# Odd layer: gate products ahead of the next queries, one late logarithm and exponential load for keys, queries and output

**Profile.** One profiled execution on the slowest core, in us unless ns is written; L12 is line 12 of the kernel. 1 busy time (PEld: TensorE's weight loads), 2 busy tenths in 40 slices (PEclk: granted clock), 3 DMA queues, 4 the chain that ended last, 5 costly groups with the idle time before them and its releaser, 6 DMA issues.

```text
span 2726.9 us, 32824 instructions
## 1 busy us (share of the span) xinstructions
PE 2598.2 (95%) x12094; PEld 2035.6 (75%) x12094; DVE 1604.0 (59%) x2701; ACT 1034.1 (38%) x1599; POOL 1146.9 (42%) x1447
## 2 busy tenths in 40 slices
PE   8999988999999988999999899998999997999998
PEld 6888867888888666777777678886887765766666
DVE  4644665767667633444434455554988975366666
ACT  3222343434343333333333232224344656344442
POOL 4665532333333243333333356664554423433331
PEclk9999998999999999999999999999999998999999
DMA  3333321112221122222122223222232111321211
GB/s 125 99 100 99 95 64 43 57 60 62 62 62 45 57 72 62 64 71 64 63 69 66 70 78 95 91 93 94 89 97 78 60 41 54 100 62 55 63 55 39
DMA packets 57112, 196.10 MB, mean 72 GB/s; under 512 B 6416, under 2 KB 8976, under 8 KB 56976
## 3 DMA queue, kind: packets, MB, share of 16 engines
q1 hardware_dynamic: 55824, 192.90, 22.6%
q10 hardware_dynamic: 1152, 1.38, 0.2%
HBM read 192.16 MB, written 2.10 MB: 71 GB/s over the span
## 4 chain that ended last, share of the span: by engine, by line
PE 86%; DVE 9%; ACT 3%; issue 2%; DMA 1%; SPq 0%; DVEq 0%; ACTq 0%
PE psum L311 23%; PE psum L313 22%; PE psum L312 22%; PE psum L1743 3%; PE psum L2427 1%; PE psum L2397 1%; DVE psum L885 1%; PE psum L424 1%; PE psum L2862 1%; PE psum L1749 1%; PE psum L2400 1%; PE psum L2421 1%; PE psum L1131 1%; PE psum L2839 1%; PE psum L2711 1%
## 5 line engine op out<-in xcount | busy, mean ns | idle before, releaser
L292 POOL TENSOR_TENSOR wlo<-raw,whi 128x256 fp32r<-128x256 f32 x1436 | 1146.4, 831 | 1546.5 <-ACT whi L277 1546.1
L311 PE MATMUL psum<-xh,whi 128*128 128x512 f32 x1832 | 769.8, 420 | 14.3 <-DVE xl L405 7.6
L313 PE MATMUL psum<-xh,wlo 128*128 128x512 f32 x1832 | 718.9, 392 | 0.0
L312 PE MATMUL psum<-xl,whi 128*128 128x512 f32 x1832 | 718.1, 392 | 0.0
L277 ACT ACTIVATE whi<-raw 128x1024 fp32r<-128x1024 f32 (+1 forms) x367 | 378.6, 1036 | 817.3 <-PE psum L313 817.3
L311 PEld LDWEIGHTS psum<-xh,whi 128*128 128x128 f32 x1832 | 346.9, 189 | 99.0 <-issue 32.4
L312 PEld LDWEIGHTS psum<-xl,whi 128*128 128x128 f32 x1832 | 347.2, 190 | 76.5 <-issue 13.7
L313 PEld LDWEIGHTS psum<-xh,wlo 128*128 128x128 f32 x1832 | 345.9, 189 | 76.0
L483 DVE TENSOR_TENSOR xT<-psum,xT 128x512 f32<-128x512 f32 x248 | 167.4, 687 | 208.8 <-PE psum L313 208.6
L311 PE MATMUL psum<-pool_yh,whi 128*128 128x512 f32 x256 | 102.5, 400 | 0.0
L312 PE MATMUL psum<-pool_yl,whi 128*128 128x512 f32 x256 | 101.7, 397 | 0.0
(11 more groups left out here) (540 smaller groups left out, 4481.4 us busy)
## 6 DMA issues: line engine op xcount, KB each, us to landing
raw<-weights_dram SPq DMA_DIRECT2D x335, 512.0 KB, 3.6
raw<-weights_dram SPq DMA_DIRECT2D x32, 384.0 KB, 3.1
xin<-x_dram SPq DMA_DIRECT2D x4, 512.0 KB, 6.8
out_dram<-y SPq DMA_DIRECT2D x4, 512.0 KB, 2.6
g_masks<-gdn_masks_dram ACTq DMA_DIRECT2D x1, 384.0 KB, 4.1
par<-params_dram SPq DMA_DIRECT2D x1, 326.5 KB, 2.9
mwork<-positions_dram ACTq DMA_DIRECT2D x1, 256.0 KB, 2.8
o_pT<-positions_dram ACTq DMA_DIRECT2D x1, 256.0 KB, 2.9
```

The lines of the kernel that those rows point to most:

```text
L292: last = pool.tensor_tensor(wlo[:, q, part], raw[:, q, part], whi[:, q, part].bitcast(F32), ALU.subtract)
L311: pe.matmul(gbank(b), whi[:, q, c:c + P], h, start=k == 0, stop=False)
L312: pe.matmul(gbank(b), whi[:, q, c:c + P], l, start=False, stop=False)
L313: done = pe.matmul(gbank(b), wlo[:, q, c:c + P], h, start=False, stop=k == nk - 1)
```

**Starting point.**

| | before |
|---|---|
| median time | 2728.07 us |
| the profiled execution: time | 2728.77 us |
| the profiled execution: span | 2726.9 us |
| granted TensorE clock, mean | 0.982 |
| TensorE busy in the span | 2598.2 us (95%) |
| first sum of the odd layer starts at | 2396.24 us |
| first scores of turn 0, 1, 2, 3 start at | 2420.02, 2492.92, 2565.82, 2638.72 us |
| one turn of 0 to 2: length, TensorE busy | 72.90, 68.76 us |
| ahead of the turns, ScalarE: exponential of the lambdas ends | 2396.10 us |
| logarithm of one key tile (128x512), ScalarE | 0.69 us |
| copy of one weight tile to the high part, ScalarE | 1.06 us |
| take of one product tile, VectorE | 0.69 us |

**Computes.**

```python
def odd_layer(x, positions, layer_idx, norm_w, w_in, q_norm_w, k_norm_w,
              lq1, lk1, lq2, lk2, subln_w, w_out):
    bsz, s, _ = x.shape
    lam_init = 0.8 - 0.6 * math.exp(-0.3 * layer_idx)
    hn = rmsnorm_2(x, norm_w)
    proj = hn @ w_in
    q, k, v, gate = jnp.split(proj, 4, axis=-1)
    q = rmsnorm_2(q.reshape(bsz, s, DIFF_HEADS, 2, DIFF_DK), q_norm_w)
    k = rmsnorm_2(k.reshape(bsz, s, DIFF_HEADS, 2, DIFF_DK), k_norm_w)
    q = partial_rotary(q, positions)
    k = partial_rotary(k, positions)
    v = v.reshape(bsz, s, DIFF_HEADS, DIFF_DV)
    f32 = jnp.float32
    lam = (jnp.exp(jnp.sum(lq1.astype(f32) * lk1.astype(f32)))
           - jnp.exp(jnp.sum(lq2.astype(f32) * lk2.astype(f32))) + lam_init)
    o = diff_attention(q, k, v, lam)
    o = rmsnorm_2(o, subln_w) * (1.0 - lam_init)
    o = o.reshape(bsz, s, D_ATTN) * jax.nn.silu(gate)
    return x + o.astype(x.dtype) @ w_out
```

**Patch.** The weight tiles of the turns are ordered keys, gates, queries, values in place of keys, queries, gates, values. The square of the queries, their sums and their logarithm come later in a turn, ahead of the last rotation product; ScalarE applies the gates' silu right behind the exponentials of the scores, and does the logarithms of keys, queries and output before one set of exponentials. The product of a key with its factor becomes a step of its own, `k_factor`, after the output is scaled. The queries' cosine product gets a buffer of its own, `qc`. The first sum ahead of the turns waits for its mask's load alone. The diff, whole but for context lines:

```diff
--- before.py
+++ after.py
@@ -2601,6 +2601,7 @@
             xq = sb("o_xq", [P, 4, SEQ])
             rr = sb("o_rr", [P, 4, SEQ])
             rk = sb("o_rk", [P, 2, SEQ])
+            qc = sb("o_qc", [P, 2, SEQ])
             qr = sb("o_qr", [P, 2, SEQ])
             kn = sb("o_kn", [P, 2, SEQ])
             vT = sb("o_vT", [P, 2, SEQ])
@@ -2628,13 +2629,13 @@
                 return 6 + 8 * i
 
             def kq_at(i, x):
-                return x if i == 0 else turn_at(i - 1) + x
+                return x if i == 0 else turn_at(i - 1) + x + (2 if x >= 2 else 0)
 
             def v_at(i, d):
                 return 4 + d if i == 0 else turn_at(i - 1) + 6 + d
 
             def gate_at(i, d):
-                return turn_at(i) + (4 if i < PAIRS - 1 else 0) + d
+                return turn_at(i) + (2 if i < PAIRS - 1 else 0) + d
 
             def out_at(i, m):
                 return S, 0, (32 + 2 * i if i < PAIRS - 1 else 38) + m // 4, m % 4
@@ -2687,13 +2688,13 @@
                 if i:
                     pe.wait_ge(*(ae.of(f"{i} ln 0") if x else ve.of(f"{i - 1} v 1")))
                 else:
-                    pe.wait_ge(*ab.at("exp"))
+                    pe.wait_ge(pos_in, 32)
                 pe.matmul(prep_bank(i, f"sum {x}"), halves, rr[:, x, :], start=True, stop=True)\
                   .then_inc(*te.done(f"{i} sum {x}"))
 
             def q_sums(pe, i):
                 pe.wait_ge(*ae.of(f"{i} square 3"))
-                pe.wait_ge(*(ae.of(f"{i} ln 1") if i else ab.at("exp")))
+                pe.wait_ge(*(ve.of(f"{i} sin 2") if i else ab.at("exp")))
                 for y in range(2 * NCH):
                     hd, t = y // NCH, y % NCH
                     last = pe.matmul(prep_bank(i, "sums q")[:, 2 * y:2 * y + 2], rr[:, 2 + hd, t * P:(t + 1) * P],
@@ -2702,7 +2703,8 @@
 
             def turn_product(pe, i, x):
                 if i:
-                    pe.wait_ge(*(ve.of(f"{i} sin {x - 1}") if x else ae.of(f"{i} ln q")))
+                    pe.wait_ge(*(ae.of(f"{i} ln 1") if x == 0 else ae.of(f"{i} ln q") if x == 3 else
+                                 ve.of(f"{i} sin {x - 1}")))
                 else:
                     pe.wait_ge(*(ae.of(f"{i} ln {x}") if x < 2 else ae.of(f"{i} ln q") if x == 2 else
                                  ve.of(f"{i} sin 0")))
@@ -2714,7 +2716,7 @@
             def square(act, i, x):
                 act.wait_ge(*free(kq_at(i, x)))
                 if i:
-                    act.wait_ge(*ve.of(f"{i - 1} rope {x}"))
+                    act.wait_ge(*(ve.of(f"{i - 1} normed {x}") if x < 2 else te.of(f"{i - 1} sums q")))
                 act.activation(rr[:, x, :], xq[:, x, :], ACT.Square).then_inc(*ae.done(f"{i} square {x}"))
 
             def ln_k(act, i, x):
@@ -2740,26 +2742,29 @@
                 act.activation(srq[:, :], srq[:, :], ACT.Exp, scale=-0.5).then_inc(*ae.done(f"{i} 1/rms q"))
 
             def cos(dve, i, x):
-                dve.wait_ge(*te.of(f"{i} sum {x}" if x < 2 else f"{i} sums q"))
+                if x < 2:
+                    dve.wait_ge(*te.of(f"{i} sum {x}"))
                 dve.wait_ge(*free(kq_at(i, x)))
-                dve.scalar_tensor_tensor(out=rr[:, x, :], in0=xq[:, x, :], scalar=(wk, wq)[x // 2], in1=cosT[:, :],
+                dve.scalar_tensor_tensor(out=rr[:, x, :] if x < 2 else qc[:, x - 2, :], in0=xq[:, x, :],
+                                         scalar=(wk, wq)[x // 2], in1=cosT[:, :],
                                          op0=ALU.mult, op1=ALU.mult).then_inc(*ve.done(f"{i} cos {x}"))
 
             def sin(dve, i, x):
                 dve.wait_ge(*te.of(f"{i} turned {x}"))
+                dve.wait_ge(*ae.of(f"{i} square {x}"))
                 dve.wait_ge(*ve.of(f"{i} cos {x}"))
                 dve.tensor_tensor(xq[:, x, :], prep_bank(i, f"turn {x}"), sinT[:, :], ALU.mult)\
                    .then_inc(*ve.done(f"{i} sin {x}"))
                 if i:
                     dve.wait_ge(*te.of(f"{i - 1} scores 15"))
                 dve.wait_ge(*ve.of(f"{i} sin {x}"))
-                dve.tensor_tensor(rr[:, x, :] if x < 2 else qr[:, x - 2, :], rr[:, x, :], xq[:, x, :], ALU.add)\
-                   .then_inc(*ve.done(f"{i} rope {x}"))
-                if x < 2:
-                    dve.wait_ge(*ae.of(f"{i} 1/rms {x}"))
-                    dve.wait_ge(*ve.of(f"{i} rope {x}"))
-                    dve.tensor_tensor(kn[:, x, :], rr[:, x, :], rk[:, x, :], ALU.mult)\
-                       .then_inc(*ve.done(f"{i} normed {x}"))
+                dst, src = (rr[:, x, :], rr[:, x, :]) if x < 2 else (qr[:, x - 2, :], qc[:, x - 2, :])
+                dve.tensor_tensor(dst, src, xq[:, x, :], ALU.add).then_inc(*ve.done(f"{i} rope {x}"))
+
+            def k_factor(dve, i, x):
+                dve.wait_ge(*ae.of(f"{i} 1/rms {x}"))
+                dve.wait_ge(*ve.of(f"{i} rope {x}"))
+                dve.tensor_tensor(kn[:, x, :], rr[:, x, :], rk[:, x, :], ALU.mult).then_inc(*ve.done(f"{i} normed {x}"))
 
             def negate(dve, i):
                 dve.wait_ge(*ae.of(f"{i} 1/rms q"))
@@ -2783,13 +2788,16 @@
 
             def takes(dve, i):
                 if i < PAIRS - 1:
-                    for x in range(4):
+                    for x in range(2):
                         take(dve, kq_at(i + 1, x), xq[:, x, :])
                         yield
                 for d in range(2):
                     take(dve, gate_at(i, d), gs[:, d, :])
                     yield
                 if i < PAIRS - 1:
+                    for x in range(2, 4):
+                        take(dve, kq_at(i + 1, x), xq[:, x, :])
+                        yield
                     for d in range(2):
                         take(dve, v_at(i + 1, d), vT[:, d, :])
                         yield
@@ -2869,28 +2877,32 @@
                 v_transposes()
                 more(1)
                 p_transposes(0, (2, 3))
+                more(1)
                 if not last_turn:
                     k_sum(pe, i + 1, 0)
+                o_products(0)
                 more(1)
-                o_products(0)
                 if not last_turn:
                     k_sum(pe, i + 1, 1)
-                more(1)
                 p_transposes(1, (0, 1))
-                if not last_turn:
-                    q_sums(pe, i + 1)
                 more(1)
                 p_transposes(1, (2, 3))
                 if not last_turn:
                     turn_product(pe, i + 1, 0)
-                more(2)
+                more(1)
                 o_products(1)
-                for x in range(1, 4):
-                    if not last_turn:
-                        turn_product(pe, i + 1, x)
+                more(1)
+                if last_turn:
+                    more(7)
+                else:
+                    turn_product(pe, i + 1, 1)
                     more(2)
-                if last_turn:
+                    turn_product(pe, i + 1, 2)
                     more(1)
+                    q_sums(pe, i + 1)
+                    more(1)
+                    turn_product(pe, i + 1, 3)
+                    more(2)
                 for hd in range(2):
                     o_transposes(hd)
                     if last_turn:
@@ -2924,11 +2936,11 @@
                                    accum_out=rs[:, x:x + 1]).then_inc(*ae.done(f"{i} exp {x}"))
                     if x in (4, 8, 12):
                         hi_after(act, S, 0, first + x // 4 - 1, True)
-                    if x in (6, 10, 14) and not last_turn:
+                    if x in (6, 10) and not last_turn:
                         square(act, i + 1, (x - 6) // 4)
                 hi_after(act, S, 0, first + 3, True)
+                silu_gates(act, i)
                 if last_turn:
-                    silu_gates(act, i)
                     o_rows(0)
                     hi_after(act, S, 0, 34, True)
                     o_squares(0)
@@ -2936,24 +2948,25 @@
                     o_squares(1)
                     hi_after(act, S, 0, 35, True)
                 else:
-                    square(act, i + 1, 3)
                     ln_k(act, i + 1, 0)
+                    o_rows(0)
                     ln_k(act, i + 1, 1)
-                    o_rows(0)
-                    ln_q(act, i + 1)
                     hi_after(act, S, 0, first + 4, True)
-                    exp_kq(act, i + 1)
+                    square(act, i + 1, 2)
                     o_squares(0)
                     o_rows(1)
+                    o_squares(1)
                     hi_after(act, S, 0, first + 5, True)
-                    silu_gates(act, i)
-                    o_squares(1)
+                    square(act, i + 1, 3)
+                    ln_q(act, i + 1)
                 act.wait_ge(*ae.of(f"{i} o square 1 3"))
                 if i:
                     act.wait_ge(*ve.of(f"{i - 1} o scaled 1"))
                 act.activation(orn[:, :], oss[:, :], ACT.Ln, scale=1.0 / P, bias=bias[:, 0:1]).then_inc(*ae.done(f"{i} o ln"))
```

(20 more changed lines are left out.)

**Forecast.** The prediction took TensorE to bound the odd layer, and summed 2728.1 us less 4.5 at the layer's start and 7.2 in three turns to 2716.4 us, range 2711.5 to 2722.0.

**Outcome.** About level: a run takes 0.46% less time than it did.

The changed kernel takes 2716.66 us (median of 6 runs, 2715.11 to 2719.59); the kernel before, run beside it, 2729.20 us (6 runs, 2727.74 to 2731.80). The ratio is 0.9954, with a 95% interval from 0.9941 to 0.9967: faster by 12.5 us.

The account below looks back on a forecast made before the run.

Parts of the forecast that it names:

- 4.5: Start of the odd layer: about 4.5 us left of a possible 8.6 us gain.
- 7.2: Three turns of the odd layer: 2.4 us less in each, 7.2 us in all.
- 6.1 us of wait: Start of the odd layer: TensorE's first sum waits 6.1 us for the exponential of the lambdas; this goes.
- 2.5 of clock: Start of the odd layer: the granted clock of 0.56 for 6.8 us after the stop costs about 2.5 us.
- 3 for the new wait: Start of the odd layer: TensorE, there at 2397.4, waits 3 us for the queries' sums, which start near 2400.4.
- 1.4 for the key factors: Start of the odd layer: VectorE multiplies keys by factors after the last rotation, holding the first scores about 1.4 us more.
- a gain of 2 us in place of 4.5: Start of the odd layer: about 2 us left if the clock falls in the new 3 us wait too.
- the chain of late query sums, logarithm and last rotation through the one shared bank: Turns, strongest other way: this chain stops TensorE for 6 us a turn, giving 2734.4 us; no chance of its own stated.
- 2.4 us a turn: Each turn: waits of 1.0 us at the first sum and 1.4 us at the third rotation go.
- The 1.5 us ahead of the output's transposes: In the turns: this 1.5 us wait stays, as scaling still follows the take of the first values.
- the vanished table loads: ScalarE in the turns: two loads of 1.28 us a turn vanish but lie off the path.
- 1.05 us per factor: Start of the odd layer: VectorE's product of each key with its factor takes 1.05 us, after the last rotation.

**Why the prediction came out.**

The main cause of the 12.5 us is three waits of TensorE. At the start of the layer one of 6.14 us gives way to one of 2.86 us, which was worth 4.35 us with the clock behind it; in each of three turns waits of 0.96 and 1.38 us vanish, which was worth 8.49 us in all. With only the wait of the layer's first sum changed, to its mask's load in place of the exponential of the lambdas, the start of the layer was 4.50 us shorter and the kernel took 2725.8 us against 2730.9. With only two moves in the turn (the first key sum one piece later on TensorE, the take of the second gate behind the second rotation's sine on VectorE; all table loads and gates in their old places) the turns went from 72.90 to 70.21 us, against 70.07 in the whole change, and the kernel took 2719.8 us.

**The total.** 2716.4 us was forecast and 2716.66 measured. That is closer than the steps deserve, and in part luck. 11.7 us of gain had been summed from 4.5 and 7.2, and the traces show 4.35 and 8.49. The sum started from the 2728.1 us of the first three runs; the six runs of the kernel before gave 2729.2, and this shift hides the larger gain. The 4.5 is itself not the sum of its terms: 6.1 us of wait and 2.5 of clock, less 3 for the new wait and 1.4 for the key factors, are 4.2.

**The start of the layer: two misses that cancel.** The forecast let the 6.1 us wait shrink to 3 us, as the queries' sums still need ScalarE's last square; 2.86 us were measured, for the reason given. It left a fall of the clock behind this shorter wait out of its sum (with it, a gain of 2 us in place of 4.5), and expected the first scores to wait 1.4 us for the key factors (VectorE's products of the keys with their inverse norms). Both were wrong. The clock did fall, with 0.70 granted over 5.6 us. In the changed kernel's chain of the critical work (start, duration, engine) the matmuls behind the queries' sums and the first rotation product stand 0.43 us apart, nearly twice their usual 0.23 us, which puts them at the lower level of the clock, 1.2 GHz:

```profile
2399.30 1.95 PE psum L2700 x16
2401.25 1.67 PE psum L2713 x2
2402.92 0.43 PE psum L311
2403.35 0.43 PE psum L312
```

From the start of the queries' sums to that of the second rotation product it took 2406.45 - 2399.30 = 7.15 us, and before the change, at full clock, 2411.78 - 2406.37 = 5.41 us: the slow clock costs 1.7 us. Behind the 6.14 us wait of before it cost 2.9, where the forecast had 2.5 (6.51 us between the starts of the two key sums, 3.59 without the wait). And the factors hold the first scores by 0.14 us only, not 1.4: both together took VectorE 1.29 us instead of the 2.1 that were reckoned, and ended at 2414.62, so that the scores start 0.46 us behind TensorE's last matmul where they start 0.32 us behind it without such a wait. So the terms are 6.14 - 2.86 = 3.28 us of waiting and 2.9 - 1.7 = 1.2 us of clock, less 0.14 us for the factors, together 4.3, against 4.35 measured from the second take to the first scores. With the factors left in their old place the start gained 4.50 us, 0.15 more.

**The turns: the mechanism was right, the size too small.** The two waits vanished in all three turns, and no new one came from the chain of late query sums, logarithm and last rotation through the one shared bank, which was forecast as the strongest way to a slower kernel. The forecast took the recorded idle time, 2.4 us a turn, as the gain; it is 2.8. What was missed is how TensorE's idle time is recorded. In the kernel before, at the rotation product that waited (timeline, only its rows):

```profile
2475.29 0.39 PE L312 MATMUL psum<-xl,whi 128*128 128x512 f32 x1
2475.52 0.39 PE L313 MATMUL psum<-xh,wlo 128*128 128x512 f32 x1
...
2477.29 1.12 PE L2711 MATMUL psum<-o_xq,o_turned 128*128 128x512 f32 x2 [1.38 <-DVE o_xq L2751]
2477.85 0.79 PE L311 MATMUL psum<-xh,whi 128*128 128x512 f32 x1
2478.48 0.40 PE L312 MATMUL psum<-xl,whi 128*128 128x512 f32 x1
```

Matmuls of a stream follow each other every 0.23 us, though each is recorded as 0.39 long. Without the wait the rotation product would have started at 2475.52 + 0.23 = 2475.75, so 1.54 us were lost and not 1.38: the idle time counts only from the recorded end. Behind the wait, the distance from the product to the piece's second matmul is 1.19 us, and 1.09 where a product of this kind had not waited. That makes 1.54 + 0.10 = 1.64 us for a recorded 1.38. At the first key sum the stretch from the transposes ahead of it to the output products behind holds the same instructions in both kernels, the piece standing behind the sum before the change and ahead of it after; first the kernel before, then the changed one:

```profile
2453.47 0.80 PE L2819 MATMUL psum<-cst,o_prob 128*128 128x128 f32 x3 [0.30 <-DVE o_pT L2994]
...
2457.52 2.39 PE L2839 MATMUL psum<-o_vt,o_pT 128*128 128x128 f32 x20
```

```profile
2448.28 0.80 PE L2827 MATMUL psum<-cst,o_prob 128*128 128x128 f32 x3 [0.30 <-DVE o_pT L3007]
...
2451.17 2.39 PE L2847 MATMUL psum<-o_vt,o_pT 128*128 128x128 f32 x20
```

It took 4.05 us before and 2.89 after, 1.16 us less for a recorded 0.96. So these two waits cost 0.2 to 0.3 us each more than recorded, together 1.16 + 1.64 = 2.80 us of the 2.82 to 2.84 by which a turn shrank. A cost of handing over from fp32 products to pieces of the weight product it is not: with one sum more directly followed by a piece in each turn of the changed kernel, the turns stayed at 70.03 to 70.07 us.

**What stays.** The 1.5 us ahead of the output's transposes stayed, as forecast, as the output is still scaled behind the take of the first values. That the vanished table loads are off the path was right too: with two of them put back ScalarE was busy 2.56 us a turn more and the turns stayed at 70.01 to 70.08 us.

**What to carry to other kernels.**

When the bounding engine waits, look at what else the waited-for engine had queued ahead of that one instruction: moving one take behind, and one sum a piece later, gave 2.7 us a turn, and cutting table loads on an engine with slack gave nothing. A semaphore wait that covers more than it must (here a mask and a bank, not the last exponential) can be the longest in a layer, here 6.14 us; but price its removal up to the next wait in line, and count the clock behind both. On TensorE, measure a wait from start to start, and not from the recorded idle time.

**What the hardware showed that was not expected.**

- The clock fell behind a wait of 2.86 us too: 0.70 was granted over the 5.6 us that follow it in the changed kernel, and 0.70 over 5.7 us where only the first wait was changed. In the turns, with waits of up to 1.6 us, 1.00 was granted throughout.
- VectorE's product of two SBUF tiles of 128x512 takes longer while GpSimd is at work. Before the change the first key factor (starting at 2410.74, GpSimd idle) took 0.69 us and the second (2414.56, while GpSimd split a weight tile from 2413.17 to 2416.88) 1.04 us. With the two moves in the turn alone, the first factor of a turn (2468.89, GpSimd busy from 2466.78 to 2470.51) took 1.04 us and the second (2474.22, GpSimd idle until 2476.59) 0.69 us, where it had taken 1.05 us before. In the first turn of the changed kernel the two factors together took 2.37 us (from 2478.57, GpSimd busy from 2477.95 to 2482.22). The Trainium skill, "GPSIMD Engine Reference", section "1. Specifications", has the two engines contend where a VectorE instruction has two SBUF inputs; these rows agree. This is why the forecast's 1.05 us per factor was too much at the start of the layer: both ran there with GpSimd idle.
- A table load costs 1.28 us and nothing behind it: in the kernel with two more of them a load starts at 2455.40 and the exponential at 2456.69. The Trainium skill, "ScalarE: Activation LUTs", section "What ACT_TABLE_LOAD costs", gives 1283 ns for the load, which agrees, and about 1380 ns more for a drain, which these rows do not show; here the measurement decides.
